# Two gate grids of a round issued back to back on TensorE, in a PEER mixture-of-experts kernel

**Trace summary.** How to read it: one execution, slowest core, us unless ns; L and a number is a source line. 1 busy time by engine, 2 the same in 40 slices (tenths; PEclk the granted TensorE clock), 3 DMA queues, 4 the chain that set the end, 5 groups by cost and what they waited for, 6 DMA issues and landing times.

```text
span 1918.4 us, 38480 instructions
## 1 busy us (share of the span) xinstructions
PE 1887.8 (98%) x13350; PEld 1691.6 (88%) x13350; DVE 1518.2 (79%) x2601; ACT 923.7 (48%) x1484; POOL 352.5 (18%) x175
## 2 busy tenths in 40 slices
PE   7999999999999999999999999999999999999998
PEld 6999999998888888888889999999888888888887
DVE  6775699957998888888886569985888888885555
ACT  3564444545555544444444444454555544444454
POOL 0005478810000000000003358870000000000000
PEclk8999999999999999999999999999999999999999
DMA  8955455555655555578874255555655555555553
GB/s 335 327 195 199 143 167 180 179 186 203 214 174 168 174 175 175 174 276 315 320 282 143 100 176 174 177 183 189 207 209 163 166 175 175 173 171 189 190 195 132
DMA packets 104183, 376.43 MB, mean 196 GB/s; under 512 B 12465, under 2 KB 12465, under 8 KB 103857
## 3 DMA queue, kind: packets, MB, share of 16 engines
q1 hardware_dynamic: 103680, 373.43, 57.2%
q0 software_dynamic: 432, 2.10, 0.3%
HBM read 374.43 MB, written 1.05 MB: 196 GB/s over the span
## 4 chain that ended last, share of the span: by engine, by line
PE 61%; issue 14%; POOL 12%; DMA 5%; DVE 4%; ACT 2%; SPq 1%; POOLq 0%; DVEq 0%; ACTq 0%
PE O L1537 12%; PE O L1539 12%; PE O L1538 12%; POOL wL L405 9%; PE ring L1503 7%; POOL wL L392 4%; PE ring L1505 4%; PE ring L1246 3%; PE ring L1247 3%; PE ring L1248 3%; DMA raw<-in_u 3%; ACT wH L436 2%; DVE wL L697 2%; PE ring L1479 2%; DMA raw<-in_w_in 1%
## 5 line engine op out<-in xcount | busy, mean ns | idle before, releaser
L436 ACT ACTIVATE wH<-raw 128x1024 fp32r<-128x1024 f32 x608 | 645.0, 1061 | 909.2 <-DMA raw<-in_v 371.8
L697 DVE TENSOR_TENSOR wL<-raw,wH 128x1024 fp32r<-128x1024 f32 x416 | 509.3, 1224 | 234.8 <-ACT wH L436 229.4
L1246 PE MATMUL ring<-hX,wH 128*128 128x256 f32 x1512 | 433.6, 287 | 4.6 <-DVE wL L685 3.0
L1247 PE MATMUL ring<-hX,wH 128*128 128x256 f32 x1512 | 428.0, 283 | 0.0
L1248 PE MATMUL ring<-hX,wL 128*128 128x256 f32 x1512 | 427.8, 283 | 0.0
L1537 PE MATMUL O<-wH,gateH 128*128 128x512 f32 x1024 | 406.2, 397 | 0.6 <-DVE gateL L1128 0.4
L1539 PE MATMUL O<-wH,gateL 128*128 128x512 f32 x1024 | 400.2, 391 | 0.0
L1538 PE MATMUL O<-wL,gateH 128*128 128x512 f32 x1024 | 398.9, 390 | 0.0
L1503 PE MATMUL ring<-hX,wH 128*128 128x512 f32 x1024 | 367.7, 401 | 0.0
L1246 PEld LDWEIGHTS ring<-hX,wH 128*128 128x128 f32 x1512 | 290.2, 192 | 6.8 <-POOL wL L405 2.8
L1247 PEld LDWEIGHTS ring<-hX,wH 128*128 128x128 f32 x1512 | 290.4, 192 | 0.1
(11 more groups left out here) (177 smaller groups left out, 2143.2 us busy)
## 6 DMA issues: line engine op xcount, KB each, us to landing
raw<-in_u SPq DMA_DIRECT2D x256, 512.0 KB, 3.4
raw<-in_v SPq DMA_DIRECT2D x256, 512.0 KB, 3.5
ada_v<-in_ada SPq DMA_DIRECT2D x40, 512.0 KB, 4.7
raw<-in_w_in SPq DMA_DIRECT2D x32, 512.0 KB, 4.3
raw<-in_w_q SPq DMA_DIRECT2D x32, 512.0 KB, 3.5
ada_s<-in_ada SPq DMA_DIRECT2D x20, 512.0 KB, 5.3
ada_f<-in_ada SPq DMA_DIRECT2D x16, 512.0 KB, 10.5
raw<-in_w_out SPq DMA_DIRECT2D x16, 512.0 KB, 3.9
```

What stands on the lines that cost most here:

```text
L436: nc.scalar.activation(wH[s % RAW][:, :], raw[s % RAW][:, :], ACT.Copy).then_inc(s_h, 1)
L697: nc.vector.tensor_tensor(wL[s % RAW][:, :], raw[s % RAW][:, :], wH[s % RAW][:, :].bitcast(fp32), ALU.subtract).then_inc(s_low, 1)
L1246: mm(bank[:, 0:T], a, xH[:, k0 + k, :], start=(first and k == 0), stop=False)
L1247: mm(bank[:, 0:T], a, xL[:, k0 + k, :], start=False, stop=False)
```

**Old kernel.**

| what | before |
|---|---|
| time, median of 3 | 1919.25 us (1918.92 to 1920.28) |
| profiled execution's own time | 1920.16 us |
| its span | 1918.4 us |
| TensorE (PE) busy | 1887.8 us, 98% |
| VectorE (DVE) busy | 1518.2 us, 79% |
| ScalarE (ACT) busy | 923.7 us, 48% |
| wide matmul, line 1503, mean of one | 401 ns |
| gate grid matmuls, line 1479 | 2048 of 128 x 64 float16, 82.0 us busy |
| their waits for `oneA` | 1.2 us in all, 3 times |
| VectorE's low parts, line 697 | 416, mean 1224 ns; idle before them 234.8 us, 229.4 of it for ScalarE |
| load of a `u` or `v` tile | 512 KB, 3.4 and 3.5 us to landing |

**Computes.**

```
def _peer(h, w_q, k1, k2, u_tab, v_tab):
    ...
    eidx = jnp.take_along_axis(cidx, pos, axis=-1)
    gate = jax.nn.softmax(best, axis=-1).astype(h.dtype)

    def block(args):
        hc, ic, gc = args
        act = jnp.einsum('chkd,cd->chk', jnp.take(u_tab, ic, axis=0), hc)
        return jnp.einsum('chk,chkd->cd', _gelu(act) * gc, jnp.take(v_tab, ic, axis=0))
```

**Patch.** In a round, TensorE issued group 0's grid behind tile 2 and group 1's grid behind tile 0 of the next round; both now stand behind tile 2 of their own round. VectorE makes group 1's one-hots in step 1 (was 2), its `oneA` in step 2 (was 3), and multiplies both groups in step 3 (group 1 was in step 1 of the next round). The last round of a band keeps its order on TensorE, `grids(i, 0)` in step 1 and `grids(i, 1)` in step 2.

```diff
                 def gate_step(i, s, band, first=False, last=False):
 
-
-
                     if s == 0:
                         one_hot(i, 0, band, first)
                         if last:
@@
                     if s == 1:
                         if not last:
                             times_gates(i, 0, band)
-                        if not first:
-                            multiply(i - 1, 1, band)
+                        one_hot(i, 1, band)
                         if last:
-                            one_hot(i, 1, band)
                             times_gates(i, 1, band)
-                    if s == 2:
-                        if last:
-                            multiply(i, 0, band)
-                            multiply(i, 1, band)
-                        else:
-                            one_hot(i, 1, band)
-                    if s == 3 and not last:
+                    if s == 2 and not last:
                         times_gates(i, 1, band)
+                    if s == (2 if last else 3):
                         multiply(i, 0, band)
+                        multiply(i, 1, band)
...
-                def grid_step(i, s, band, first=False, last=False):
-
-                    if s == 0 and not first:
-                        grids(i - 1, 1, band)
+                def grid_step(i, s, band, last=False):
+
                     if s == (1 if last else 2):
                         grids(i, 0, band)
-                    if s == 2 and last:
+                    if s == 2:
                         grids(i, 1, band)
```

More of the change, by code:

```diff
@@ L1514, in banded @@
                         wide_product(BASE["u", layer] + BAND, i, s, ring[s])
-                        grid_step(i, s, 0, first, last)
+                        grid_step(i, s, 0, last)
                 banded(0, first=True)
@@ L1547, in _ @@
                         pe.wait_ge(s_bank_a, 4 + ACT_EVACS + ACT_PER_LAYER * (layer + 1))
-                    grid_step(0, s, 1, first=True)
+                    grid_step(0, s, 1)
                 with pe.Fori(1, PAIRS - 1) as i:
```

**Predicted.** TensorE, 98% busy, was taken to bound both stages. Rounds growing by wait less turn, 30 x (1.45 - 0.1) us in the expert stage and 30 x 0.95 us in the value stage, add 69 us: 1989 us, range 1970 to 2007.

**Outcome.** Change in run time: +3.6%.

The changed kernel takes 1986.8 us (median of 4 runs, 1985.56 to 1988.06) against 1919.09 us for the kernel before (also 4 runs): a ratio of 1.0359, 95% interval 1.0347 to 1.0371. It is 67.7 us slower.

A forecast was written before the change was run, and what follows sets the result against it.

The forecast's parts named there:

- That VectorE's idle time would not help: Both stages: VectorE's idle time is pinned to TensorE, as raw slots refill only after TensorE has left them.
- Where the chain hangs: Changed rounds: the chain hangs on TensorE's own tile 0, so each round repeats the wait.
- The size of the wait: Second grid: TensorE waits 1.45 us per expert round, about 1.05 us per value round.
- an idle gap: Value stage: a small idle gap absorbs part of VectorE's shift, leaving a wait of about 1.05 us.
- The turn saved: TensorE: one float32 to float16 turn and back fewer per round, 0.1 us each, 6 us over 60 rounds.
- The sum: Whole kernel: 30 x 1.35 us (expert) + 30 x 0.95 us (value) = 69 us added.
- The other side: Both stages: raw tiles land earlier, VectorE runs ahead, only the 6 us of turns remain, 1913 us; faster 4%.

The follow-up runs named there:

- the four kernels of the experiments: Changed kernel with: second grid on group 0's operands, 1915.87 us; group 1's product first, 1923.47; both grids behind tile 3, 1920.1. Kernel before with VectorE's early operands alone: 1918.37.

**Why the prediction was right.**

The prediction was 1989 us, range 1970 to 2007, with slower at 94%; measured was 1986.8 us.

**The cause.** The changed kernel multiplies group 1's grid right behind group 0's at the end of a round's tile 2, but VectorE makes that grid's operand in step 2 of the same round, behind a low part (1.23 us) and, in the expert stage, a sum (0.42 us). TensorE waits for it in each of the 60 changed rounds: 60 waits, 65.0 us in all, of a difference of 67.7 us. With the second grid reading group 0's operands, which are there in time (group 1's own gates are left out), and nothing else changed, the kernel took 1915.87 us; with the operand's product put ahead of the low part and the sum it took 1923.47 us. Both keep the two grids behind tile 2; the kernel before took 1918.88 us beside them.

**That VectorE's idle time would not help.** The prediction said that VectorE can't run ahead, since its low part waits for a raw tile that is loaded only after TensorE has left the slot. The changed trace agrees: in one expert round VectorE idles 2.07 us in front of the low part of step 1 and then works in one run until the late product. With 76% busy over the span it was still late at this point.

**Where the chain hangs.** The prediction hung the chain on TensorE's tile 0, and this step missed in most rounds. In 47 of the 60 changed rounds the last idle time of VectorE before the late product stands in front of the low part of step 1, which belongs to tile 3. The load of that tile is issued when TensorE has finished tile 3 of the round before, the first tile behind the two grids. In that expert round it was issued at 608.31 and landed at 611.67; the high part, the low part and two steps of VectorE without a gap led to the product at 617.25. So the wait carries itself on: a late grid makes tile 3 late, then its load, then the next product. Only in 11 rounds, all in the expert stage, did the last idle time stand in front of step 2's own low part, of tile 0; in the other two, the first rounds of the value bands, it stood in front of a gate's low part.

**The queue.** The product's place in VectorE's queue counted: the Trainium skill, TensorE: Matmul & The Clock Gate, section "Architectural detail: the array is 16× 32×32, not 1× 128×128", says that VectorE's queue is strictly first in, first out. The runs agree: the product overtook nothing by itself, and moved ahead of the low part and the sum it ended the wait in all but 16 of 60 rounds.

**The size of the wait.** Predicted were 1.45 us in the expert stage and 1.05 us in the value stage. By the distance between the starts of a round's two grids, less the 0.48 us of the first, the mean was 1.34 and 1.31 us (layers 0 and 1) in the expert stage and 1.14 and 1.19 us in the value stage. The first is a mean of two kinds of rounds: 1.52 and 1.41 us in the first eight of each layer, most of which have modulation work of 1.28 us on VectorE and more loads (213 GB/s against 168 in two such stretches), and 1.12 and 1.21 us in the last six. In nine of the ten longest expert waits (1.41 to 2.20 us) step 2's own low part was late, for want of its high part, which had waited for its load; one such load, with a modulation tile issued just ahead of it, took 4.2 us from issue to landing (541.93 to 546.17), against 3.4 us for the load of the round above. The estimate was too high for the plain rounds by 0.2 to 0.3 us and had no term for the loaded ones; the two partly cancel. In the value stage it was too low by about 0.1 us: the same working without the 0.26 us taken off for an idle gap gives 1.31 us, so too much was taken off. The prediction sized the wait by shifting both engines in one round of the old trace, and not by the loop through tile 3, so that it came this near is in part luck.

**The turn saved.** Predicted were 0.1 us for each turn from float32 to float16 matmuls and back. With the operand in time a value round takes 11.96 us in place of 12.09, so 0.13 to 0.14 us. The gain was real and small beside the wait. It wasn't all to be had: the kernel with group 0's operands was 3.0 us faster than the one before, against 60 x 0.13 = 8 us. Part of the rest is that its rounds with modulation work waited for group 0's operand (3.8 us in all).

**The sum.** The waits add to 74.7 us by issue distance, the turns take 60 x 0.13 = 7.8 us off, the kernel before had 1.2 us of such waits that are replaced, and two dips of the clock (below) add about 3 us: 74.7 - 7.8 - 1.2 + 3 = 68.7 us, against 67.9 us by which the stretches from a band's first grid to its last grew, and 69 us predicted. That the sum came within 2 us is partly luck: the expert stage was taken 5 us too high (40.5 us against 35.7) and the value stage 4 us too low (28.5 against 32.3).

**The other side.** The forecast's way to a faster kernel, VectorE ahead in time and only the turns left, gave 1913 us. Had the operand been there in time, about that would have come: with group 0's operands the kernel took 1915.87 us. What stood in the way was mostly the order of VectorE's steps, 63 of the 68 us; with the order mended and group 1's own operand the kernel was still 4.6 us slower than the one before (1923.47 us).

**What to carry to other kernels.**

When two uses of data on the critical engine are put together, the later one moves earlier, and so does its deadline: ask on the producer's side where in its queue the operand then stands, and what else stands in front of it. An engine with a quarter of its time idle can be late in every round, if its idle time is pinned to the loads and its work comes behind them. A producer's step that feeds the critical engine soonest goes first in the queue, ahead of work with a tile or two to spare; here that one move was worth 63 us. And find the loop that a wait closes: here the load that made the next product late was one that the late grid itself had put back.

**What the runs showed that was not expected.**

After two of the longest waits the granted clock fell. In the changed kernel TensorE stood idle 2.04 us before the grid at 492.67 and 2.02 us before the one at 1598.82; the windows behind them:

```profile
492.67:494.20 1.53, 1.53 (x21) 1.40 (x22) 1.06 (x1) 1.01 (x3) 0.00 (x0) 0.81 0.29 118
494.20:497.20 3.00, 3.00 (x11) 2.56 (x11) 3.00 (x6) 1.37 (x2) 0.00 (x0) 0.53 0.00 0
...
1600.40:1602.00 1.60, 1.60 (x5) 1.22 (x5) 1.60 (x4) 0.59 (x1) 0.00 (x0) 0.50 0.00 0
```

The last three numbers are the granted clock, the DMA share and GB/s: the clock went to half, which is 1.2 of 2.4 GHz, and in the fourth band's first round the matmuls of 0.39 us then took 0.63 us. The Trainium skill, TensorE: Matmul & The Clock Gate, section "What's actually happening", names these two levels, and the rows agree. From the second grid of the round to the next round's first, such a round took 13.23 us (expert) and 13.08 us (value), where others without TensorE's modulations took 11.65 to 11.87 and 11.45 to 11.49 us: about 1.4 and 1.6 us each. A wait of 1.85 us (grid at 671.32) was followed by no such loss. In the traces of the kernel before and of the four kernels of the experiments, in the four stretches from a band's first grid to its last, where no wait for `oneA` was longer than 0.9 us, the granted clock is 1.00 throughout. So it seems that a wait can cost more than its own length: that idle time caused the dips is what this and the order of events suggest, and no run here took it apart.
